# More fillers in TensorE's waits during the routing of a mixture-of-experts block

## The chip, the cores and the metric

The kernel runs on one core of one Trainium2 chip. A core has TensorE (PE: products and transposes, writing to PSUM), VectorE (DVE), ScalarE (ACT), GpSimd (POOL) and SyncE (SP, which issues most of the transfers here). The metric is the device time of one execution in microseconds (us); the profile gives, for one execution, the span from the first to the last instruction. TensorE's clock has two levels here, 1.2 and 2.4 GHz; the profile prints the granted clock as a share of the higher one, 0.50 or 1.00, or a value between for a stretch in which it changed.

## The reference

One layer of an encoder over 1024 tokens of width 1024: a convolution mixer, and then a mixture of experts whose routing is where the change lies. Cut to that part:

```python
def hier_moe(h, w_rg, b_rg, w_re, b_re, w_gate, w_up, w_down):
    lg = xt @ w_rg + b_rg                       # 4 groups
    g_idx = argmax(lg); g_prob = softmax(lg)[g_idx]
    le = (xt @ w_re + b_re)[group g_idx]        # 8 experts in the group
    top_l, top_i = lax.top_k(le, 2)
    weight = g_prob * softmax(top_l)
    expert = g_idx * 8 + top_i
    order = argsort(expert); counts = bincount(expert, length=32)
    padded = ceil(counts / 128) * 128
    dest = pstart[e_sorted] + rank              # a row for each (token, expert)
    tok_buf[dest] = t_sorted; w_buf[dest] = w_sorted
    blk_e = searchsorted(pend, arange(n_blocks) * 128)
    yb = (silu(xb @ w_gate[e]) * (xb @ w_up[e])) @ w_down[e]     # per block of 128 rows
    out = zeros.at[tok_buf].add(yb * w_buf)
```

## The kernel before

Every fp32 product of the large stages is split into a high and a low part and done as three products of 512 columns (lines 1619 to 1621). After the mixer, TensorE takes the router's products for the last tokens (L1816, 36 columns each) and the program enters the routing, in which VectorE does a long chain of small steps and TensorE helps with a few narrow products:

- VectorE finds group and experts of the tokens (from `DVE_AT["routing"]` to `DVE_AT["mask"]`, 27 steps), and gives `s_mask`. TensorE then makes the rank of each token within its expert (L1853 to L1855, `s_rank`).
- VectorE makes the blocks of each expert (`s_nb`); TensorE sums them to starts (L1858, L1859, `s_start`, `s_pend`).
- VectorE makes the place of each (token, choice) pair: the steps from `DVE_AT["places"]` on, ten up to `rowf` (L1451), two more to `DVE_AT["one_hot"]`, and for each choice k a one-hot matrix `oh_r` (L1456, `s_ohr`).
- `tokens_of_rows(k)` (L1864) turns the one-hots into the token of each row, eight products for each k. From them VectorE makes `idx_all` (L1469, L1470, `s_pos`), with which GpSimd gathers the first rows `xg`. `weights_of_rows` (L1872) does the same for the weights, 16 fp32 products of 48 columns; the first ten stand ahead of the gathered rows in TensorE's order, the last six behind the transposes of the first gathered block.
- The expert stage: for each block of 128 rows, TensorE transposes the gathered rows (L1893), ScalarE and VectorE split them into `xT_hi` and `xT_lo` (L1493), and TensorE does gate, up and down products. The weights come by DMA to `e_raw`; ScalarE makes `e_hi` (L915, L921), and VectorE `e_lo` (L1485, L1489). A buffer of `e_raw` is loaded again when its `e_lo` is done, and `e_hi` is written again when TensorE has used the chunk (`gu_used`). TensorE's order is written out by hand; it takes its products in that order.

A filler is a product that nobody reads: `ones` times a part of `rows`, 256 columns, into a part of PSUM that is free then. `fill_along(first, last, every)` puts one at each `every`-th VectorE step of a stretch: TensorE waits for that step's count on `dv` and then issues the filler.

Of the kernel before, what the change touches and what calls it, by code (L numbers as in the profile page):

```python
# [33 lines left out]
P = 128  # L34
# [38 lines left out]
def encoder_block(nc, x, c, w_ada, b_ada, g_norm1, w_in, conv_a, w_a_out, conv_b, b_conv_b, ln_g, ln_b,  # L73
# [17 lines left out]
    with ExitStack() as ctx:  # L91
# [86 lines left out]
        def rt(name, shape, dtype=F32):  # L178
            n = int(np.prod(shape[1:])) * 4
            t = at(name, ro[0], shape, dtype)  # L180
            ro[0] += (n + 31) // 32 * 32
            assert ro[0] <= oS + T4
            return t
# [13 lines left out]
        mask = rt("mask", [P, NT, NE])  # L197
# [211 lines left out]
        def _(sp):  # L409
# [44 lines left out]
            def load_slab(n):  # L454
                slot, _, before = slab_turn(n)
                sp.wait_ge(w_lo_done, before + 1 + CREDIT_SLAB)
                sp.dma_start(raw3[:, slot], slab_out(n)).then_inc(wr_full[slot], 16)
# [19 lines left out]
            for j in range(KT):  # L477
                sp.wait_ge(sp_g[1], 16 * (j + 1))
                load_tile(sp, M_GB + 2 * j, d_g[1][j * P:(j + 1) * P, :])
                sp.wait_ge(sp_ma, 16 * (j + 1))  # L480
                load_tile(sp, M_GB + 2 * j + 1, d_ma[j * P:(j + 1) * P, :])
                if j < KT - 3:
                    load_slab(n0 + KT + 3 + j)
                else:
                    k = j - (KT - 3)
                    slot, _, before = slab_turn(WO_SLAB + k)
                    sp.wait_ge(w_lo_done, before + 1 + CREDIT_SLAB)
                    sp.dma_start(wo_raw(k), w_o[k * P:(k + 1) * P, :]).then_inc(wr_full[slot], 16)
# [1125 lines left out]
        def _(pe):  # L1614
# [47 lines left out]
            for q in range(2):  # L1662
                pe.wait_ge(s_macc, q + 1)
                for k in range(KT):
                    n = (4 + q) * KT + k
# [168 lines left out]
            def filler(n, width):  # L1834

                for _ in range(n):
                    t.matmul(ps[:, 0, H:H + width], ones[:], rows[:, GT2, 0:width], start=True, stop=True)

            def fill_along(first, last, every):

                for value in range(DVE_AT[first] + 1, DVE_AT[last] - every, every):
                    pe.wait_ge(dv, value)
                    filler(1, 2 * P)
# [2 lines left out]
            router(NT - 2)  # L1846
            router(NT - 1)
            pe.wait_ge(s_h2Tc, NT)
            fill_along("routing", "mask", 4)

            pe.wait_ge(s_mask, 1)
            pe.wait_ge(ev2, KT + NT)
# [1 line left out]
            t.matmul(ps[:, 0, 0:NT * NE], ones[:], cum[:, 0:NT, :].rearrange("p i e -> p (i e)"), start=False, stop=True)  # L1854
            t.matmul(ps[0:NE, 1, 0:1], cum[:, NT, :], ones[:, 0:1], start=True, stop=True).then_inc(s_rank, 1)  # L1855

            pe.wait_ge(s_nb, 1)
            t.matmul(ps[:, 3, 0:NE], nb_b[:], tri[0:NE, 0:NE], start=True, stop=True).then_inc(s_start, 1)  # L1858
            t.matmul(ps[0:NE, 3, H:H + 1], tri_i[0:NE, 0:NE], nb_e[:], start=True, stop=True).then_inc(s_pend, 1)  # L1859

            def tokens_of_rows(k):

                for i in range(NT):
                    last = t.matmul(ps[:, 2, 0:NBLK], oh_r[:, k, i, :], inv_t[:, k, 0, i, :],  # L1864
                                    start=(k == 0 and i == 0), stop=(k == 1 and i == NT - 1))
                return last

            def weights_of_rows(first, end):

                for n in range(first, end):  # L1870
                    k, i = n // NT, n % NT
                    last = t.matmul(ps[:, 3, H // 2:H // 2 + NBLK], oh_r[:, k, i, :].bitcast(F32), inv_b[:, k, 1, i, :],  # L1872
                                    start=(n == 0), stop=(n == 2 * NT - 1))
                return last

            fill_along("places", "one_hot", 4)
            for k in range(2):
                pe.wait_ge(s_ohr, k + 1)
                last = tokens_of_rows(k)
            last.then_inc(s_inv, 1)  # L1880
            pe.wait_ge(s_cmp, 1)
            t.matmul(ps[0:1, 1, H:H + NBLK + 1], ones[0:NE, 0:1], cmp_b[:], start=True, stop=True).then_inc(s_tabp, 1)
            pe.wait_ge(s_ohr, 3)
            weights_of_rows(0, 10)


            pe.wait_ge(s_pos, 1)
# [130 lines left out]
```

## Time and profile before

| what | value |
|---|---|
| time, median of 3 runs | 1623.97 us (1623.68 to 1624.56) |
| the profiled execution: its time, its span | 1624.82 us, 1623.2 us |
| TensorE busy | 1566.9 us, 97% of the span |
| VectorE busy | 1334.0 us, 82% |
| ScalarE busy | 689.4 us, 42% |
| data moved | 352.61 MB, mean 217 GB/s |

The busy time of TensorE is that of pipelined products, whose ends are modelled. The granted clock averages 0.984 over the span. An fp32 product that isn't split shows as two records, one of a split product as one.

### The profile page before, as it was taken

The numbers are of one execution on the slowest core, as the hardware profiler recorded it, in microseconds if no ns is written. First come the engines' busy times: TensorE is split into PE (matmuls) and PEld (weight loads), VectorE is DVE, ScalarE is ACT, GpSimd is POOL, SyncE is SP. The second block draws the span as 40 slices with busy tenths as digits, with TensorE's granted clock in tenths as the row PEclk, the third lists the DMA queues.
The fourth block names the chain that finished last, engine by engine and source line by source line (L and its number), as shares of the span: only waits on it lengthen the run. The fifth ranks groups of instructions, "written<-read, shape, count | busy, mean of one in ns | idle before, by whom it ended". The sixth has DMA issues, their size and how long they took to land.

```text
span 1623.2 us, 21209 instructions
## 1 busy us (share of the span) xinstructions
PE 1566.9 (97%) x7099; PEld 1296.7 (80%) x7099; DVE 1334.0 (82%) x1159; ACT 689.4 (42%) x583; POOL 309.1 (19%) x218
## 2 busy tenths in 40 slices
PE   6999999999999999999999998999999999999993
PEld 6888888888888888868888876788888888888882
DVE  5687869697978788789456468999999999999986
ACT  6501110111111010347222124877777777777763
POOL 1000000000000000000000002366334334433432
PEclk9999999999999999999999997999999999999997
DMA  9223323232323241744453345999999999999975
GB/s 353 92 77 106 104 78 116 81 113 91 116 65 116 65 136 35 231 143 143 156 189 126 118 185 212 378 381 387 393 366 377 375 380 391 377 390 386 374 267 223
DMA packets 167938, 352.61 MB, mean 217 GB/s; under 512 B 17473, under 2 KB 91225, under 8 KB 167894
## 3 DMA queue, kind: packets, MB, share of 16 engines
q1 hardware_dynamic: 150836, 309.57, 52.2%
q0 software_dynamic: 16992, 42.32, 8.6%
q8 instruction: 25, 0.41, 0.1%
q10 hardware_dynamic: 67, 0.17, 0.0%
q14 instruction: 18, 0.14, 0.0%
HBM read 324.90 MB, written 46.67 MB: 229 GB/s over the span
## 4 chain that ended last, share of the span: by engine, by line
PE 91%; DVE 5%; DMA 1%; ACT 1%; issue 1%; ACTq 0%; POOLq 0%; POOL 0%; DVEq 0%; SPq 0%
PE ps L1619 28%; PE ps L1621 28%; PE ps L1620 28%; PE ps L1893 2%; DVE conv_acc_b L1204 1%; PE ps L1898 1%; PE ps L1635 1%; PE ps L1643 1%; PE ps L1816 1%; DVE B_lo L1290 1%; PE ps L1727 0%; PE ps L1666 0%; DMA prow<-in_ln_conv_b_dram 0%; PE ps L1800 0%; DVE f_o L1585 0%
## 5 line engine op out<-in xcount | busy, mean ns | idle before, releaser
L1619 PE MATMUL ps<-A_hi,w_hi 128*128 128x512 f32 x1024 | 400.0, 391 | 1.6 <-DVE A_lo L1139 1.6
L1620 PE MATMUL ps<-A_lo,w_hi 128*128 128x512 f32 x1024 | 399.0, 390 | 0.0
L1621 PE MATMUL ps<-A_hi,w_lo 128*128 128x512 f32 x1024 | 398.9, 390 | 0.0
L1485 DVE TENSOR_TENSOR e_lo<-e_raw,e_hi 128x2048 fp32r<-128x2048 f32 x132 | 301.3, 2291 | 11.4 <-ACT e_hi L915 11.3
L1204 DVE SCALAR_TENSOR_TENSOR conv_acc_b<-glu,colc,conv_acc_b 128x1024 f32<-128x1024 f32 x232 | 298.0, 1285 | 10.2 <-DVE rows L1189 0.6
L915 ACT CAST e_hi<-e_raw 128x2048 fp32r<-128x2048 f32 x132 | 252.6, 1917 | 43.9 <-PE ps L1621 43.9
L1619 PEld LDWEIGHTS ps<-A_hi,w_hi 128*128 128x128 f32 x1024 | 192.7, 188 | 42.7 <-issue 2.7
L1620 PEld LDWEIGHTS ps<-A_lo,w_hi 128*128 128x128 f32 x1024 | 192.7, 188 | 40.4 <-issue 0.5
L1621 PEld LDWEIGHTS ps<-A_hi,w_lo 128*128 128x128 f32 x1024 | 192.7, 188 | 40.1
L1619 PE MATMUL ps<-e_hi,xT_hi 128*128 128x512 f32 x528 | 213.1, 404 | 0.0
L1621 PE MATMUL ps<-e_hi,xT_lo 128*128 128x512 f32 x528 | 207.4, 393 | 0.0
L1620 PE MATMUL ps<-e_lo,xT_hi 128*128 128x512 f32 x528 | 206.8, 392 | 0.0
L1489 DVE TENSOR_TENSOR e_lo<-e_raw,e_hi 128x2048 fp32r<-128x2048 f32 x64 | 146.1, 2284 | 0.0
L663 POOL DMA_INDIRECT d_x<-y_sb,s_idx x31 | 85.9, 2772 | 301.1 <-DVE y_sb L1510 272.5
L1056 DVE TENSOR_TENSOR w_lo<-w_raw,w_hi 128x1024 fp32r<-128x1024 f32 x72 | 90.0, 1251 | 61.9 <-ACT w_hi L773 58.6
L921 ACT CAST e_hi<-e_raw 128x2048 fp32r<-128x2048 f32 x64 | 122.7, 1920 | 42.1 <-PE ps L1621 41.7
L773 ACT CAST w_hi<-w_raw 128x1024 fp32r<-128x1024 f32 x72 | 73.6, 1049 | 153.5 <-PE ps L1621 153.5
L1621 PEld LDWEIGHTS ps<-e_hi,xT_lo 128*128 128x128 f32 x528 | 99.7, 189 | 21.8
L1619 PEld LDWEIGHTS ps<-e_hi,xT_hi 128*128 128x128 f32 x528 | 100.3, 190 | 18.8
L1620 PEld LDWEIGHTS ps<-e_lo,xT_hi 128*128 128x128 f32 x528 | 100.2, 190 | 19.0
L1619 PE MATMUL ps<-e_hi,hT_hi 128*128 128x512 f32 x264 | 104.7, 397 | 3.0 <-DVE hT_lo L1504 3.0
L1621 PE MATMUL ps<-e_hi,hT_lo 128*128 128x512 f32 x264 | 104.2, 395 | 0.0
(309 smaller groups left out, 2035.2 us busy)
## 6 DMA issues: line engine op xcount, KB each, us to landing
e_raw<-in_w_gate_dram SPq DMA_DIRECT2D x132, 512.0 KB, 5.8
e_raw<-in_w_up_dram SPq DMA_DIRECT2D x132, 512.0 KB, 7.3
e_raw<-in_w_down_dram SPq DMA_DIRECT2D x66, 1024.0 KB, 7.3
w_raw<-in_w_in_dram SPq DMA_DIRECT2D x56, 512.0 KB, 4.4
stream<-in_w_ada_dram SPq DMA_DIRECT2D x36, 512.0 KB, 5.6
xn<-in_x_dram SPq DMA_DIRECT2D x8, 512.0 KB, 12.6
ada_a<-in_w_ada_dram SPq DMA_DIRECT2D x8, 512.0 KB, 11.4
d_short<-conv_acc_a POOLq DMA_DIRECT2D x8, 512.0 KB, 4.1
```

The source lines that it names most:

```text
L663: g.indirect_dma_start(d_x1, bass.IndirectOffsetOnAxis(ap=idx_ap, axis=0), rows_ap, None, bounds_check=S - 1, oob_is_err=False, compute_op ...
L773: a.copy(w_hi[:, slot, :], w_raw[:, slot, :]).then_inc(w_hi_done, 1)
L915: a.copy(e_hi[:, q, :], e_raw[:, q, :]).then_inc(gu_hi, 1)
L921: a.copy(e_hi[:, 4 + q, :], e_raw[:, 4 + q, :]).then_inc(d_hi, 1)
L1056: v.tensor_tensor(w_lo[:, slot, :], w_raw[:, slot, :], w_hi[:, slot, :].bitcast(F32), ALU.subtract).then_inc(w_lo_done, 1)
L1204: lstep(v.scalar_tensor_tensor(conv_acc_b[:], glu[:, t:t + S], w, conv_acc_b[:], ALU.mult, ALU.add))
L1485: v.tensor_tensor(e_lo[:, q, :], e_raw[:, q, :], e_hi[:, q, :].bitcast(F32), ALU.subtract).then_inc(gu_lo, 1)
L1489: v.tensor_tensor(e_lo[:, 4 + q, :], e_raw[:, 4 + q, :], e_hi[:, 4 + q, :].bitcast(F32), ALU.subtract).then_inc(d_lo, 1)
L1619: t.matmul(dst, st_hi, mv_hi, start=first, stop=False)
L1620: t.matmul(dst, st_hi, mv_lo, start=False, stop=False)
L1621: return t.matmul(dst, st_lo, mv_hi, start=False, stop=last)
L1893: last = t.transpose(ps[:, bank, k * P:(k + 1) * P], cols_k, ident[:])
```

## The change

The change adds fillers to TensorE's order and nothing else; the other engines keep their instructions and order. Two stand ahead of the routing steps, the fillers along the routing come at every third VectorE step rather than every fourth, four come after the rank's products, one at each VectorE step of the places up to `rowf`, two between the token products of k=0 and k=1, and one behind each two of the first ten weight products.

```diff
             pe.wait_ge(s_h2Tc, NT)
-            fill_along("routing", "mask", 4)
+            filler(2, 2 * P)
+            fill_along("routing", "mask", 3)
...
             t.matmul(ps[0:NE, 1, 0:1], cum[:, NT, :], ones[:, 0:1], start=True, stop=True).then_inc(s_rank, 1)

+            filler(4, 2 * P)
             pe.wait_ge(s_nb, 1)
...
-            fill_along("places", "one_hot", 4)
+            fill_along("places", "one_hot", 1)
             for k in range(2):
                 pe.wait_ge(s_ohr, k + 1)
                 last = tokens_of_rows(k)
+                if k == 0:
+                    filler(2, 2 * P)
             last.then_inc(s_inv, 1)
...
             pe.wait_ge(s_ohr, 3)
-            weights_of_rows(0, 10)
+            for n in range(0, 10, 2):
+                weights_of_rows(n, n + 2)
+                filler(1, 2 * P)
```

TensorE's order from the last router product to the token products, before (L1837 is a filler, L1853 to L1855 the rank, L1858 and L1859 the starts, L1864 the tokens of rows, both choices in one row):

```order
L1816 MATMUL ps<-w_r_104,x1T_last 128x36 x8
L1837 MATMUL ps<-rows,ones 128x256 x6
L1853 MATMUL ps<-mask,tri 128x256
L1854 MATMUL ps<-cum,ones 128x256
L1855 MATMUL ps<-ones,cum 32x1
L1858 MATMUL ps<-tri,nb_b 128x32
L1859 MATMUL ps<-nb_e,tri_i 32x1
L1837 MATMUL ps<-rows,ones 128x256 x2
L1864 MATMUL ps<-inv_t,oh_r 128x48 x16
```

The same place of TensorE's order now (the lines of the later products have moved by one and two):

```order
L1816 MATMUL ps<-w_r_104,x1T_last 128x36 x8
L1837 MATMUL ps<-rows,ones 128x256 x10
L1854 MATMUL ps<-mask,tri 128x256
L1855 MATMUL ps<-cum,ones 128x256
L1856 MATMUL ps<-ones,cum 32x1
L1837 MATMUL ps<-rows,ones 128x256 x4
L1860 MATMUL ps<-tri,nb_b 128x32
L1861 MATMUL ps<-nb_e,tri_i 32x1
L1837 MATMUL ps<-rows,ones 128x256 x10
L1866 MATMUL ps<-inv_t,oh_r 128x48 x8
L1837 MATMUL ps<-rows,ones 128x256 x2
```

The six fillers along the routing have become ten, there are four where none was behind the rank, ten where two were along the places, and two stand between the token products. Behind these, from the product of the expert table to the transposes of the first gathered rows, TensorE's order before is this:

```order
L1882 MATMUL ps<-cmp_b,ones 1x49
L1872 MATMUL ps<-inv_b,oh_r 128x48 x10
L1924 TENSOR_LOAD tab
L1924 ISA x2
L1925 TENSOR_LOAD tab
L1925 ISA x2
L1893 MATMUL ps<-ident,xg 128x128 x8
L1872 MATMUL ps<-inv_b,oh_r 128x48 x6
```

And now the beginning of the same place:

```order
L1886 MATMUL ps<-cmp_b,ones 1x49
L1874 MATMUL ps<-inv_b,oh_r 128x48 x2
L1837 MATMUL ps<-rows,ones 128x256
L1874 MATMUL ps<-inv_b,oh_r 128x48 x2
L1837 MATMUL ps<-rows,ones 128x256
```

The pair of weight products and filler comes five times; the loads of the table, the transposes and the last six weight products follow as before.

## Rows read from the trace of the kernel before

**Rows 1.** The page's chain that ended last, shares of the span by engine.

```profile
PE 91%; DVE 5%; DMA 1%; ACT 1%; issue 1%; ACTq 0%; POOLq 0%; POOL 0%; DVEq 0%; SPq 0%
```

**Rows 2.** Expert stage's stretch: length; busy PE, PEld, DVE, ACT, POOL; clock, DMA, GB/s.

```profile
1100.00:1200.00 100.00, 100.00 (x471) 83.03 (x471) 98.68 (x64) 74.46 (x50) 44.53 (x24) 1.00 1.02 387
```

**Rows 3.** The same view, stretches of 2 us in the routing.

```profile
964.00:966.00 2.00, 1.92 (x16) 1.81 (x16) 1.76 (x5) 1.28 (x1) 0.00 (x0) 1.00 0.97 281
966.00:968.00 2.00, 0.00 (x0) 0.00 (x0) 1.93 (x5) 0.00 (x0) 0.23 (x1) 0.52 1.02 408
...
974.00:976.00 2.00, 1.28 (x6) 0.82 (x6) 1.71 (x5) 1.99 (x3) 1.23 (x1) 1.00 1.01 414
...
980.00:982.00 2.00, 1.21 (x2) 0.50 (x2) 1.79 (x7) 1.57 (x1) 0.00 (x0) 0.50 0.00 0
...
1002.00:1004.00 2.00, 2.00 (x7) 1.58 (x6) 0.32 (x2) 0.57 (x1) 0.00 (x0) 0.59 0.97 358
```

**Rows 4.** TensorE's timeline (start, duration, line, records, idle before) in the routing.

```profile
968.16 5.49 PE L1837 MATMUL ps<-rows,ones 128*128 128x256 f32 x12 [2.23 <-DVE gsm L1358]
974.56 0.70 PE L1853 MATMUL ps<-mask,tri 128*128 128x256 f32 x2 [0.92 <-DVEq L1421]
975.10 0.59 PE L1854 MATMUL ps<-cum,ones 128*128 128x256 f32 x2
...
978.28 0.40 PE L1858 MATMUL ps<-tri,nb_b 32*128 32x32 f32 x2 [2.43 <-DVEq L1436]
...
984.52 1.90 PE L1864 MATMUL ps<-inv_t,oh_r 128*128 128x48 f32 x8 [2.51 <-DVE oh_r L1456]
986.85 1.90 PE L1864 MATMUL ps<-inv_t,oh_r 128*128 128x48 f32 x8 [0.42 <-DVE oh_r L1456]
988.68 0.32 PE L1882 MATMUL ps<-cmp_b,ones 32*1 32x49 f32 x2
988.93 4.50 PE L1872 MATMUL ps<-inv_b,oh_r 128*128 128x48 f32 x20
993.51 1.98 PE L1893 MATMUL ps<-ident,xg 128*128 128x128 f32 x8
995.29 2.63 PE L1872 MATMUL ps<-inv_b,oh_r 128*128 128x48 f32 x12
```

**Rows 5.** TensorE's timeline at the first expert block, one record a row.

```profile
997.85 0.80 PE L1619 MATMUL ps<-e_hi,xT_hi 128*128 128x512 f32 x1
...
1003.56 0.43 PE L1620 MATMUL ps<-e_lo,xT_hi 128*128 128x512 f32 x1
...
1006.15 1.11 PE L1893 MATMUL ps<-ident,xg 128*128 128x128 f32 x8
1007.01 0.48 PE L1619 MATMUL ps<-e_hi,xT_hi 128*128 128x512 f32 x1
...
1012.56 1.11 PE L1893 MATMUL ps<-ident,xg 128*128 128x128 f32 x8
```

**Rows 6.** VectorE's timeline in the same time, and one row of ScalarE's.

```profile
981.85 0.17 DVE L1451 SCALAR_TENSOR_TENSOR rowf<-blkf,posf 128x16 f32<-128x16 f32 x1
...
990.57 4.49 DVE L1485 TENSOR_TENSOR e_lo<-e_raw,e_hi 128x2048 fp32r<-128x2048 f32 x2 [0.17 <-issue]
996.57 1.23 DVE L1493 TENSOR_TENSOR xT_lo<-ps,xT_hi 128x1024 fp32r<-128x1024 f32 x1 [1.51 <-ACT xT_hi L925]
...
1005.38 2.29 DVE L1485 TENSOR_TENSOR e_lo<-e_raw,e_hi 128x2048 fp32r<-128x2048 f32 x1 [3.06 <-ACT e_hi L915]
...
1003.43 1.91 ACT L915 CAST e_hi<-e_raw 128x2048 fp32r<-128x2048 f32 x1 [6.89 <-PE ps L1621]
```

**Rows 7.** TensorE's timeline at the program's start, products of a filler's shape.

```profile
43.24 1.20 PE L1649 MATMUL ps<-xn,ident 128*128 128x256 f32 x2
...
50.92 2.05 PE L1649 MATMUL ps<-xn,ident 128*128 128x256 f32 x4
```

**Rows 8.** The page's DMA issues: each KB, median us to landing.

```profile
e_raw<-in_w_up_dram SPq DMA_DIRECT2D x132, 512.0 KB, 7.3
```

## The prediction

> **What bounds the kernel now.** I read the chain that ended last first: 91% of it is TensorE, 5% VectorE, 1% DMA [rows 1]. Nothing is worth much that doesn't let TensorE do its products sooner or faster. Then the expert stage in stretches: TensorE is busy in all 100.00 of 100 us and VectorE in 98.68, with the clock at 1.00 [rows 2]. That stage is a fixed amount of TensorE work (with VectorE almost as full), so a start that is earlier by x ends it earlier by x, if the first turns can follow.
>
> What is left is the routing, between the last router product and the first products of the experts. The stretches of 2 us show the granted clock there [rows 3]. TensorE is busy with the router's 36-column products up to 966 at 1.00 (2.4 GHz); in the next stretch it does nothing and the clock is 0.52, that is, at the lower level (0.50, 1.2 GHz) almost from the start. By 974:976, behind six fillers that took from 968.16 to 973.65 [rows 4], it is 1.00. Then TensorE has little: the wide products of the rank end at 975.10 + 0.59 = 975.7 (a small one ends just behind, at 975.8) and the next begins at 978.28, and in 980:982 the clock is back at 0.50. It stays there over the products of tokens and weights and rises only in 1002:1004 (0.59), after 5.7 us of dense 512-column products.
>
> The TensorE rows of that stretch [rows 4] give what the lower level costs. The eight token products of k=1 take 988.68 - 986.85 = 1.83 us (the next product, of the table, stands at 988.68); the first 20 records of the weights take 4.50; the eight transposes of the first gathered rows 995.29 - 993.51 = 1.78. The experts' first products [rows 5]: 13 records from 997.85 to 1003.56, 0.44 each; the first 24 need 1006.15 - 997.85 = 8.30 us, the next 24, at 1.00, 1012.56 - 1007.01 = 5.55. Eight transposes at 1.00 take 1007.01 - 1006.15 = 0.86, which is 0.483 of 1.78; I use that ratio for the narrow products.
>
> Who waits for whom: the token products of k=1 are on the path, since VectorE needs them for the row indices, which start the gather. Behind the transposes stands xT_lo, which ends at 996.57 + 1.23 = 997.80, just before the dense products begin. Later VectorE idles 3.06 us for e_hi, and ScalarE, which makes e_hi, waits 6.89 us for TensorE [rows 6]. So in the first expert block VectorE has slack and TensorE has none.
>
> **The change, part by part.** The order has 31 fillers in place of 8. A filler is one fp32 product with 256 columns in two records. At the half pace such a product costs 2.05 - 1.20 = 0.85 us, from two products and one of the same shape at the program's start [rows 7], which I take for half pace, the dearer reading. At full pace it is between 0.43, half of that, and 0.54, the step from the mask product to the next of the same width [rows 4].
>
> Two fillers ahead of the routing, and eight along it instead of six. Six fillers, one per four steps, took 5.49 us [rows 4], so a step is some 0.23 and one filler per three steps comes each 0.7 us. At half pace eight take 6.8 us from 968.16, up to 975.0, half a microsecond past the mask (974.56); but VectorE's first use of the rank comes only after its weight steps, and the rank's products could end 1 us later than 975.8 unseen. With the clock up before the last of them, as now, they end by about 974. Cost: nothing.
>
> Four fillers behind the rank's products: 975.8 + 4 x (0.43 to 0.54) = 977.5 to 978.0, and the next product was ready at 978.28. Cover 0.3 to 0.8 us at full clock; at half, 979.2, 0.9 late.
>
> Ten fillers along the places, up to rowf, which ends at 981.85 + 0.17 = 982.02 [rows 6]. The first six come at VectorE's pace, some 0.45; the last four one behind another, to 983.4 to 984.0. The token products of k=0 start at 984.52: nothing, with 0.5 us of cover. At half pace ten take 8.5 us from 979.0 and would end 3 us late.
>
> Two fillers between the token products: 984.52 + 0.88 + (0.86 to 1.08) = 986.3 to 986.5, against 986.85: nothing at full clock, but at half 984.52 + 1.83 + 1.7 = 988.05, 1.2 late.
>
> Five among the first ten weight products. At full clock these take 4.50 x 0.483 = 2.17 and the fillers 2.15 to 2.7, together 4.3 to 4.9.
>
> The sum, if the clock stays at 1.00 from 974 on:
> 1. Tokens of k=1: 1.83 x 0.483 = 0.88, so 0.95 saved (bounds 0, at half clock, and 0.95). Row indices, gather, table and the first two e_lo come 0.95 earlier; the gathered rows are there at 992.55, not 993.5.
> 2. Weights with fillers start at 988.93 - 0.95 = 987.98 and end between 992.3 and 992.9; the transposes start at 992.6 (bounds 992.55 and 992.9) and end 1.11 later [rows 5], at 993.7, against 995.49. From there to the dense products it took 997.85 - 995.49 = 2.36: 996.05. VectorE's two e_lo end at 990.57 + 4.49 - 0.95 = 994.1, in time; the last weights end at about 994.7. So the dense products start 1.8 us earlier (1.5 to 1.85).
> 3. The first 24 dense products run at 5.55 instead of 8.30: 2.75.
>
> Sum 4.55 us (4.25 to 4.6 if all holds). For carrying it on: ScalarE's e_hi of the second block follows TensorE at once and VectorE had 3.06 us idle ahead of it, so the chain of VectorE that delays the second block moves with TensorE.
>
> The profiled execution took 1624.82 (span 1623.2 and 1.6 around it): 1624.82 - 4.55 = 1620.3. It lies 0.85 above the median of the three runs, 1623.97, against which it would be 1619.4. How many dense products run slowly is a part of the scatter of before, and it goes away with the change, so I stay near the first: 1620.1, 0.24% under the median. What a measurement of this kernel can tell from no change is about 0.2%, 3.25 us: 1620.7.
> On that scatter the Trainium skill, "TensorE: Matmul & The Clock Gate" (What's actually happening), says that the moment of the rise isn't tied to the program and that one kernel showed 6, 11 or 14 slow products; the trace here has 13, of one execution only. [...]
>
> **The rivals.**
> *The clock falls all the same, and the fillers stand in the way.* The weakest place is between 983.5 and 988: there TensorE does only 16 narrow products, two fillers and about a microsecond of nothing. The clock fell in 966:968 behind narrow products that kept TensorE busy all the time [rows 3], which speaks for it; that it stayed at 1.00 over 974:976 with 1.28 us of work in 2 speaks against it. If it falls there, the tokens gain nothing and the ten weights with five fillers take 4.50 + 5 x 0.85 = 8.75 from 988.93, to 997.7. The transposes start 4.2 us late, and the rest is as before: 1624.8 + 4.2 = 1629, or 1626 if the clock comes back on the way. It decides when the clock is at 0.50 as the first weights begin: five fillers then cost 4.25 us where 0.1 is free.
> The Trainium skill, same page (Step-by-step: what each phase is for), says that only weight loads are pulled ahead and products stay in program order; by that rule a filler at half pace delays every product behind it, which gives the same 1629. No row of before shows a late product behind a filler.
> *It holds until the gather and falls in the wait for xT_lo*, where TensorE has 12 narrow records and about 1.3 us of nothing (994.7 to 996.05). Then only steps 1 and 2 stay, and the dense products start slow again: 1624.8 - 1.8 = 1623.0; 1621.5 if the slow stretch is short.
> *Gain given back to data or VectorE.* The reloads of gate and up go out when e_lo is done, 0.95 earlier, but are wanted some 4.6 earlier. The median landing is 7.3 us [rows 8]: from 994.1 - 2.2 = 991.9 that is 999.2, wanted at 996.05 + 2.8 = 998.85. A few tenths to 1.5 late; most of it goes into VectorE's 3.06. 1620.5 to 1622.
>
> **How the numbers follow.** Clock holds all through: 0.62, time 1620.1, its own range 1619.3 to 1621.0. Falls among tokens or weights: 0.17, 1626 to 1629. Falls before the dense products: 0.11, 1621.5 to 1623. Given back: 0.10, 1620.5 to 1622. The range 1618.8 to 1624.6 takes in all but the second and a little below the first. Faster by over 0.2% (under 1620.7): four fifths of the first and a third of the last, 0.53. Slower by over 0.2% (over 1627.2): most of the second with the clock not coming back, and I put it at 0.14. Within: 0.33.
>
> **What would show it.** Right: the clock at 1.00 in every stretch from 974 to 1006; token products of k=1 in about 0.9 us; the first dense product 1.8 us earlier and 24 of them in about 5.55; VectorE's 3.06 us before e_lo much shorter or all shifted; TensorE busy 100 of 100 us from 1100 on as now. Wrong: 0.50 anywhere from 984 to 998, with weights and fillers up to 997; or full clock, but ScalarE's e_hi waiting for the DMA of e_raw.

## The result: 1627.2 us, slower by 0.18%

| | before | changed |
|---|---|---|
| median of 13 executions | 1623.9 us (1623.16 to 1626.01) | 1627.17 us (1624.64 to 1628.57) |
| ratio to before, 95% interval | | 1.0018 (1.0010 to 1.0027) |
| the profiled execution | 1624.82 us, span 1623.2 | 1627.17 us, span 1625.5 |

A second timing (c1 below) gave 1.0019 (1.0010 to 1.0028). It is slower by a little less than the 0.2% that the prediction set as its line, and both intervals exclude a ratio of 1. The forecast was 1620.1, with 1618.8 to 1624.6 as its range: the time went the other way, to where the first rival had put it (1626 to 1629). In two of the timings below (e6 and e8) one execution was disturbed and took thousands of microseconds; it stands in no range, count or median given here.

The expert stage is what it was [rows 2]: TensorE busy throughout, VectorE almost.

```profile
1100.00:1200.00 100.00, 100.00 (x470) 83.09 (x469) 98.68 (x63) 74.38 (x51) 40.14 (x23) 1.00 1.02 385
```

The stretches of the routing in the changed kernel, columns as in [rows 3]. In this execution everything lies 1.4 us later from the router on (below).

```profile
974.00:976.00 2.00, 1.14 (x5) 0.34 (x4) 1.64 (x7) 1.97 (x5) 0.00 (x0) 1.00 1.02 418
980.00:982.00 2.00, 1.81 (x10) 1.32 (x10) 1.41 (x4) 2.00 (x2) 0.00 (x0) 1.00 0.04 16
986.00:988.00 2.00, 1.70 (x12) 1.57 (x12) 1.93 (x4) 0.00 (x0) 0.00 (x0) 1.00 0.00 0
988.00:990.00 2.00, 1.57 (x12) 1.05 (x10) 1.74 (x6) 0.00 (x0) 0.00 (x0) 1.00 0.00 0
990.00:992.00 2.00, 1.51 (x9) 1.40 (x9) 1.60 (x9) 0.00 (x0) 0.06 (x1) 0.82 0.00 0
992.00:994.00 2.00, 2.00 (x9) 1.82 (x8) 1.83 (x2) 0.00 (x0) 1.70 (x2) 0.50 0.16 35
998.00:1000.00 2.00, 2.00 (x10) 1.74 (x9) 0.00 (x0) 0.00 (x0) 0.00 (x0) 0.50 1.04 406
1000.00:1002.00 2.00, 2.00 (x14) 2.00 (x12) 0.52 (x1) 1.01 (x1) 0.68 (x2) 0.62 0.94 352
```

The clock, at 0.50 from 980 on in before, is in this execution held at 1.00 over the places and both token products. It falls inside 990:992 (0.82: at about 991.3), during the first filler behind the first two weight products. TensorE's timeline shows what stood there, and what it cost (a number in brackets is the idle time before, with what ended it):

```profile
980.74 4.71 PE L1837 MATMUL ps<-rows,ones 128*128 128x256 f32 x20
986.30 1.07 PE L1866 MATMUL ps<-inv_t,oh_r 128*128 128x48 f32 x8 [0.86 <-DVE oh_r L1456]
987.22 1.11 PE L1837 MATMUL ps<-rows,ones 128*128 128x256 f32 x4
988.63 1.07 PE L1866 MATMUL ps<-inv_t,oh_r 128*128 128x48 f32 x8 [0.30 <-DVE oh_r L1456]
989.63 0.24 PE L1886 MATMUL ps<-cmp_b,ones 32*1 32x49 f32 x2
990.49 0.65 PE L1874 MATMUL ps<-inv_b,oh_r 128*128 128x48 f32 x4 [0.62 <-DVEq L1467]
990.97 0.90 PE L1837 MATMUL ps<-rows,ones 128*128 128x256 f32 x2
991.66 0.93 PE L1874 MATMUL ps<-inv_b,oh_r 128*128 128x48 f32 x4
992.38 1.19 PE L1837 MATMUL ps<-rows,ones 128*128 128x256 f32 x2
...
998.48 1.92 PE L1899 MATMUL ps<-ident,xg 128*128 128x128 f32 x8
1000.19 2.07 PE L1874 MATMUL ps<-inv_b,oh_r 128*128 128x48 f32 x12
1002.76 0.50 PE L1619 MATMUL ps<-e_hi,xT_hi 128*128 128x512 f32 x1 [0.50 <-DVE xT_lo L1493]
```

Up to the tokens every group of fillers ends in its wait, as the sum had it (the ten along the places at 985.45, the tokens of k=0 start at 986.30). From the places to the weights TensorE had 0.86, 0.30 and 0.62 us of idle, two fillers and only narrow products; then the clock is down, and two weight products and a filler take 1.71 us (0.72 + 0.99 in the chain below). Weights and fillers take 998.48 - 990.49 = 8.0 us where 4.3 to 4.9 were reckoned, and the transposes stand behind them. The chain that ended last shows the fillers on the path; these are its pieces in that stretch (start, length, work):

```profile
992.59 0.99 PE ps L1837 x2
993.57 0.72 PE ps L1874 x4
994.29 0.99 PE ps L1837 x2
995.28 0.72 PE ps L1874 x4
996.00 0.99 PE ps L1837 x2
996.99 0.72 PE ps L1874 x4
997.71 0.99 PE ps L1837 x2
998.69 1.72 PE ps L1899 x8
```

To compare executions apart from what happens ahead of the router, I count from the start of the last router product, 963.95 in the trace of before and 965.38 here:

```profile
963.95 1.98 PE L1816 MATMUL ps<-w_r,x1T_last 128*128 128x36 f32 x16
```

```profile
965.38 1.98 PE L1816 MATMUL ps<-w_r,x1T_last 128*128 128x36 f32 x16
```

| kernel | to the first transposes | to the dense products | first 24 of these | to the third transposes |
|---|---|---|---|---|
| before | 29.56 | 33.90 | 8.30 | 48.61 |
| changed | 33.10 | 37.38 | 5.58 | 49.40 |
| changed, second trace (c1) | 33.68 | 37.96 | 5.59 | 49.98 |
| e1, no fillers among the weights | 29.08 | 33.42 | 7.04 | 46.88 |
| e2, only these | 33.74 | 38.01 | 6.82 | 51.26 |
| e3, four more in the gaps | 29.25 | 32.83 | 5.59 | 44.86 |
| e4, routing and rank only | 29.48 | 33.82 | 6.92 | 47.15 |
| e5, denser | 28.99 | 32.57 | 5.59 | 44.60 |
| e6, one behind the table | 33.79 | 38.07 | 6.92 | 51.43 |
| e7, as e3, none among the weights | 29.54 | 35.23 | 6.44 | 48.10 |
| e8, as e3 without the last two | 33.93 | 38.21 | 8.29 | 52.93 |
| e9, as e5, half as wide among the weights | 29.39 | 32.98 | 5.57 | 44.98 |

In the changed kernel the transposes come 3.5 us late and the dense products 3.5 late; then the first 24 take 5.58 instead of 8.30, since the clock has come back at 1001.5 (0.62 in 1000:1002), and of the 3.5 only 0.8 are left. The other 1.4 of the difference between the two traced spans lie ahead of the router, in code that is the same; c1's last router product starts at 963.54, so that is scatter. In all the traces it starts between 962.82 and 965.38.

The medians differ by 3.3 us, and no single trace shows just that. To the third transposes the kernels with a lost clock and no added fillers among the weights (before, e1, e4, e7) need 46.9 to 48.6 us, the two traces of the change 49.4 and 50.0, and executions in which the clock was still down at the dense products (e2, e6, e8) 51.3 to 52.9. So how much the fillers among the weights cost depends on when the clock came back.

### The profile page after: what moved, and what is told of

Same layout as the page of the kernel before. It is cut to its first block, busy times and chain, and to the rows that moved or that the text cites. A ratio compares the mean times of both kernels' runs of the same rounds, so it can differ in the third digit from the quotient of the medians.

```text
span 1625.5 us, 21300 instructions
## 1 busy us (share of the span) xinstructions
PE 1573.4 (97%) x7145; PEld 1301.1 (80%) x7145; DVE 1334.4 (82%) x1159; ACT 687.8 (42%) x583; POOL 304.0 (19%) x218
## 4 chain that ended last, share of the span: by engine, by line
PE 89%; DVE 6%; DMA 1%; ACT 1%; issue 1%; ACTq 0%; POOLq 0%; DVEq 0%; POOL 0%; SPq 0%
PE ps L1619 27%; PE ps L1621 27%; PE ps L1620 27%; PE ps L1899 2%; DVE conv_acc_b L1204 1%; PE ps L1904 1%; PE ps L1635 1%; PE ps L1643 1%; PE ps L1816 1%; DVE B_lo L1290 1%; DMA stream<-d_short 1%; DVE e_lo L1485 0%; PE ps L1727 0%; DMA prow<-in_ln_conv_b_dram 0%; PE ps L1666 0%
```

## The experiments

Theory A is the first rival of the prediction: the clock falls among tokens and weights, and the five fillers among the weights, at half pace, delay the transposes. Theory B: a filler costs by standing in TensorE's order, at any clock and in any group.

**e1: no fillers among the weights.**

```diff
-            for n in range(0, 10, 2):
-                weights_of_rows(n, n + 2)
-                filler(1, 2 * P)
+            weights_of_rows(0, 10)
```

> The change without the five fillers among the first ten weight products; everything else of it stays. Theory A (the clock falls as the weights begin, and the five fillers at half pace delay the transposes of the gathered rows): the loss of the change goes away, 1623.0 to 1624.2, ratio to before 0.999 to 1.000; in the trace the ten weights take 4.5 us at 0.50 and the transposes start within 0.3 us of the landing. Theory B (the fillers cost by standing in TensorE's order at any clock, at the rank, the places and the tokens too): 26 of 31 are still there and most of the loss of 3.3 us stays, 1626 or more.

Measured: ratio 1.0001 (0.9992 to 1.0010), median 1624.97 (before took 1624.19 on that chip). The clock falls in this trace as well, during the tokens of k=1, and the ten weights run at half pace:

```profile
987.66 1.77 PE L1866 MATMUL ps<-inv_t,oh_r 128*128 128x48 f32 x8 [0.29 <-DVE oh_r L1456]
989.36 0.32 PE L1886 MATMUL ps<-cmp_b,ones 32*1 32x49 f32 x2
989.61 4.50 PE L1874 MATMUL ps<-inv_b,oh_r 128*128 128x48 f32 x20
994.04 1.98 PE L1897 MATMUL ps<-ident,xg 128*128 128x128 f32 x8
```

This is theory A's result: the whole loss goes with these five. The weights alone, at half pace, end at about 994.1, and the transposes start there, at about the distance from the router that they have in before (29.08 against 29.56). Theory B, which had 1626 or more, is out.

**e2: only the fillers among the weights, in the kernel before.**

```diff
-            weights_of_rows(0, 10)
+            for n in range(0, 10, 2):
+                weights_of_rows(n, n + 2)
+                filler(1, 2 * P)
```

> The kernel before with the five fillers among the weights alone. There the clock was at 0.50 at the weights (980 to 1003), so by theory A the five cost their full 0.85 us each and hit the path: + 3.5 to + 5 us, 1627.5 to 1629. By theory B five of the 23 new fillers cost a fifth of 3.3: + 0.7 us, 1624.6.

Measured: ratio 1.0027 (1.0018 to 1.0036), 4.4 us by that ratio, median 1628.92, as theory A had it. The transposes come 4.2 us later than in before (33.74 against 29.56), which is what the rival had worked out.

**e4: of the change, only routing and rank.**

```diff
-            fill_along("places", "one_hot", 1)
+            fill_along("places", "one_hot", 4)
...
-                if k == 0:
-                    filler(2, 2 * P)
...
-            for n in range(0, 10, 2):
-                weights_of_rows(n, n + 2)
-                filler(1, 2 * P)
+            weights_of_rows(0, 10)
```

> Of the change only the fillers ahead of and along the routing and behind the rank (two, eight, four); places, tokens and weights as before. Theory A: these lie in waits, so no change, 1623.5 to 1624.3. Theory B: eight of 23 new fillers, + 1.1 us, 1625.

Measured: ratio 1.0001 (0.9993 to 1.0010), median 1624.55. These fillers cost nothing, and alone they bring nothing.

**e3: four more, where the changed kernel's trace shows idle.**

```diff
             fill_along("places", "one_hot", 1)
+            filler(1, 2 * P)
...
             t.matmul(ps[0:1, 1, H:H + NBLK + 1], ones[0:NE, 0:1], cmp_b[:], start=True, stop=True).then_inc(s_tabp, 1)
+            filler(1, 2 * P)
             pe.wait_ge(s_ohr, 3)
...
             weights_of_rows(10, 2 * NT).then_inc(s_inv, 1)
+            filler(2, 2 * P)
```

> The change with four more fillers where its trace shows TensorE idle: one ahead of the tokens of k=0 (idle 0.86 us), one behind the table product (idle 0.62), two behind the last six weights (idle 0.50). Theory A: if they keep the clock at 1.00 through the weights and into the dense products, the dense products start at the same distance from the router's last product as in before or 0.5 us earlier, and 24 of them take 5.5 us, not 8.3: 1620.5 to 1622. If the clock falls all the same, 1627 to 1629. Theory B: four more fillers cost 0.5 us more than the change, 1627.7.

Measured: ratio 0.9991 (0.9981 to 1.0002), median 1622.09. Ten of twelve executions take 1620.34 to 1623.41, two 1627.17 and 1629.88. The traced one is of the first kind: the clock is at 1.00 through the weights, the transposes start at about the same distance as in before (29.25 against 29.56), the dense products 1.1 us earlier, and 24 of them take 5.59. So fewer fillers (e1) only took the loss away, and more of them give a little, where the clock holds; that e3 is faster than before isn't shown, since its interval reaches 1.0002. The two late executions have no trace; that the clock was lost in them is read from their times.

**e5: two more, of half the width.**

```diff
             filler(1, 2 * P)
+            filler(1, P)
             for k in range(2):
...
                 if k == 0:
                     filler(2, 2 * P)
+                    filler(1, P)
```

> The fillers of e3, and two more of half the width (128 columns, 0.21 us at full clock) in what was left idle there: one ahead of the tokens of k=0 (idle 0.42 us), one between the two token products (idle 0.30). Theory A (the clock falls where TensorE has little wide work between the places and the weights, in more executions the less of it there is): the executions of 1627 and 1630 that e3 still had become fewer, median 1621 to 1622, ratio to before 0.998. If the two are already dear (they stand ahead of the tokens): 0.1 to 0.2 us later than e3 in the executions that hold.

Measured: ratio 0.9985 (0.9976 to 0.9994), median 1622.57, a little over the expected, all eleven executions within 1620.69 to 1623.19. It beats before, by 0.15%; the change was not timed beside it. Its TensorE timeline, to be read beside that of the changed kernel:

```profile
977.26 5.36 PE L1837 MATMUL ps<-rows,ones 128*128 128x256 f32 x24
982.82 1.07 PE L1866 MATMUL ps<-inv_t,oh_r 128*128 128x48 f32 x8 [0.20 <-DVE oh_r L1456]
983.74 1.33 PE L1837 MATMUL ps<-rows,ones 128*128 128x256 f32 x6
985.14 1.07 PE L1866 MATMUL ps<-inv_t,oh_r 128*128 128x48 f32 x8
986.15 0.24 PE L1889 MATMUL ps<-cmp_b,ones 32*1 32x49 f32 x2
986.32 0.70 PE L1837 MATMUL ps<-rows,ones 128*128 128x256 f32 x2
987.01 0.65 PE L1874 MATMUL ps<-inv_b,oh_r 128*128 128x48 f32 x4
...
991.01 0.66 PE L1837 MATMUL ps<-rows,ones 128*128 128x256 f32 x2
991.81 1.22 PE L1903 MATMUL ps<-ident,xg 128*128 128x128 f32 x8
992.87 1.44 PE L1874 MATMUL ps<-inv_b,oh_r 128*128 128x48 f32 x12
994.14 1.09 PE L1837 MATMUL ps<-rows,ones 128*128 128x256 f32 x4
995.39 0.50 PE L1619 MATMUL ps<-e_hi,xT_hi 128*128 128x512 f32 x1 [0.16 <-DVE xT_lo L1493]
```

Idle of 0.86, 0.30 and 0.62 us has become 0.20 and twice too little to be shown. In this trace a pair of weights with its filler takes 0.88 us, and the five end as the rows land.

**e6: one filler behind the table product, the rest as in the change.**

```diff
             t.matmul(ps[0:1, 1, H:H + NBLK + 1], ones[0:NE, 0:1], cmp_b[:], start=True, stop=True).then_inc(s_tabp, 1)
+            filler(1, 2 * P)
             pe.wait_ge(s_ohr, 3)
```

> The change with one more filler, behind the table product, where its trace shows the clock fall after 0.62 us of idle. Theory A with that place as the one that decides: most executions hold through the weights, 1621 to 1623.5. If the place ahead of the tokens, or the wait for xT_lo, is needed as well, a mixture, median 1624 to 1627.

Measured: ratio 1.0006 (0.9994 to 1.0018), median 1625.98, a mixture with a gap: four executions at 1621.62 to 1622.03, seven at 1625.11 to 1631.01. The traced one is of the second kind, and its clock fell at about 988.6 (0.66 in 988:990), during the tokens of k=1 and ahead of the new filler at 989.06. By the times, one filler holds the clock in about a third of the executions. The gap ahead of the tokens seems to count too: e8, which has this filler and one in that gap, has eight of eleven within 1623.80, though with so few executions four against eight isn't clear of chance.

**e7: the fillers of e3 without those among the weights.** The edit is that of e1, on e3.

> The fillers of e3 without the five among the weights. Theory A: ten weight products of 48 columns alone, and the wait for the gathered rows behind them, don't keep the clock; it falls there, but nothing late is queued, so about as e1: 1623.5 to 1624.5. If the fillers among the weights aren't needed to keep the clock, as e3 without its slow executions: 1621.

Measured: ratio 1.0001 (0.9992 to 1.0010), median 1624.26. In the trace the clock falls in 990:992 (0.55: at about 990.2), while the ten weights are still being done, and ahead of the 1.88 us of waiting for the rows:

```profile
988.00:990.00 2.00, 2.00 (x17) 1.61 (x16) 1.60 (x10) 0.00 (x0) 0.15 (x1) 1.00 0.00 0
990.00:992.00 2.00, 1.28 (x8) 1.11 (x7) 1.83 (x2) 0.00 (x0) 1.70 (x2) 0.55 0.16 35
```

```profile
988.40 2.88 PE L1874 MATMUL ps<-inv_b,oh_r 128*128 128x48 f32 x20
```

So the wait for the rows, which theory A named beside the weights, wasn't needed for the fall. The fillers among the weights, which make the loss of the change, are also needed for the gain.

**e8: the fillers of e3 without the last two, ahead of the dense products.**

```diff
             weights_of_rows(10, 2 * NT).then_inc(s_inv, 1)
-            filler(2, 2 * P)
```

> The fillers of e3 without the two behind the last six weights, ahead of the dense products. If the clock falls in the wait for xT_lo (a rival of the prediction), the dense products start at 0.50 in a part of the executions and these take 2 to 2.7 us more than in e3: median 1622.5 to 1624.5. If not, as e3, 1621 to 1622.5.

Measured: ratio 0.9989 (0.9980 to 0.9999), median 1622.65; eight of eleven executions up to 1623.80, three at 1625.33 to 1630.46. As e3 within the intervals: whether the last two matter is not settled. The traced execution is the longest of these three, and there the clock fell during the tokens of k=1 (0.96 in 986:988, 0.50 after), long before the place of the two.

**e9: e5 with fillers of half the width among the weights.**

```diff
             for n in range(0, 10, 2):
                 weights_of_rows(n, n + 2)
-                filler(1, 2 * P)
+                filler(1, P)
```

> e5 with the five fillers among the weights half as wide (128 columns). If they still keep the clock: the weights end about 1 us earlier, which nothing waits for, so as e5, 1621.5 to 1622.8. If they don't: the clock falls there and the five cost 0.43 instead of 0.85 each, 2.1 in all, of which the wait for the gathered rows hides little: 1624.5 to 1626.5, or a mixture of both.

Measured: ratio 0.9987 (0.9978 to 0.9996), median 1622.63, all eleven within 1619.88 to 1623.71. c1, timed beside it on the same chip, has 1627.54. Half the work among the weights keeps the clock as well (1.00 in the trace, and by the times), and TensorE now waits 0.93 us for the rows, so the fillers there have cover again.

**c1: the change a second time.**

> The change as it is, a second time, for its scatter beside that of before on one chip and for a second trace. Theory A: no execution holds the clock up to the dense products, so none near 1621; they spread from about 1624 (the clock falls late, behind most of the fillers among the weights, or comes back before the dense products) to 1629 (it falls as the weights begin), median 1626.5 to 1627.5. In the trace the ten weights with their fillers take 7 to 8.8 us. If the slow first result was an upstream delay, as 1.4 us of it in that one trace, the median falls to 1625.

Measured: ratio 1.0019 (1.0010 to 1.0028), median 1627.54, eleven executions from 1625.31 to 1629.24. So the first result wasn't a matter of that trace's late router. With its thirteen none of 24 is under 1624.6, where most executions of e3, and all of e5 and e9, are. In this trace the clock fell earlier, in 986:988 (0.59); the tokens of k=1 took 1.90 us, and the transposes came 4.1 us later than in before.

## Why the prediction was wrong, step by step

**The step that failed is the premise of the sum**, "if the clock stays at 1.00 from 974 on", to which I gave 0.62. It stayed to 986 or 991 and not through the weights, in both traces and, by the times, in all 24 executions. The place had been named ("between 983.5 and 988"), with its two fillers and a microsecond of nothing; I took 974:976, with 1.28 us of work in 2 and the clock still at 1.00, for the nearer row. The experiments show that this row said too little. By the times, with one of the holes filled the clock held in four executions of eleven (e6), with two in eight of eleven (e8), with two more fillers behind the last weights in ten of twelve (e3), and with nearly all filled in every one (e5, e9). This sorting is a rough one, since before and e1 have single executions near 1622 as well; the clock itself is seen to hold in one trace each of e3, e5 and e9. The rival's price was right in its mechanism and size: transposes 4.2 us late by its sum, 3.5 and 4.1 in the two traces, 4.2 in e2. Two of its sizes were off and cancelled: two weights and a filler at half pace took 0.72 + 0.99 = 1.71 us, where the sum had 0.90 + 0.85 = 1.75. Its end, 1629, was a little high for the median; in both traces the clock came back behind fillers and transposes, before the dense products, and these took 2.7 us less than in before. The rival had that case as 1626.

**Step 1, the tokens of k=1** (0.95 saved), gave next to nothing even where the clock holds. The products did take 1.0 us in place of 1.83, but the next step of VectorE, `no_row`, also waits for VectorE's own work. In before it was released by the tokens, yet `inv_b`, the step ahead of it, had ended at 987.45 + 1.15 = 988.60 only, 0.19 us earlier:

```profile
987.45 1.15 DVE L1466 TENSOR_TENSOR inv_b<-inv_b,w_tok 128x384 f32<-128x384 f32 x2 [0.15 <-DVE cmp_b L1463]
988.79 0.21 DVE L1469 TENSOR_SCALAR no_row<-ps 128x48 f32<-128x48 f32 x1 [0.19 <-PE ps L1864]
```

In the changed kernel:

```profile
989.23 1.15 DVE L1466 TENSOR_TENSOR inv_b<-inv_b,w_tok 128x384 f32<-128x384 f32 x2 [0.15 <-DVE cmp_b L1463]
990.53 0.21 DVE L1469 TENSOR_SCALAR no_row<-ps 128x48 f32<-128x48 f32 x1 [0.16 <-DVE inv_b L1466]
```

The tokens are done at 989.6, and `no_row` starts at 990.53, 0.16 us behind `inv_b`. So of the 0.95 us some 0.03 could be had (0.19 - 0.16). From the start of these tokens to the transposes it takes 6.66 us in before and 6.67 in e5. The two steps of `inv_b` also hold back the weights, which wait for them 0.62 us. I had read who waits for whom at one end (the indices need the tokens) and not what else stood ahead on VectorE.

**Step 2** (dense products 1.8 us earlier): in e5, with the clock held, 33.90 - 32.57 = 1.3. Of this 0.57 is scatter from ahead of the tokens (those of k=0 start 20.00 us behind the last router product, in before 20.57, in e9 20.67), and 0.76 comes from the transposes to the dense products, where the sum had 0.9; what is missing is step 1. That weights and fillers at full pace fit ahead of the rows' landing was right (0.88 a pair, five pairs 4.4).

**Step 3** (24 dense products, 2.75 saved): 2.71 in e5, and in the changed kernel itself 2.72, since its clock was back in time.

Against the trace of before, e5 is 4.0 us earlier at the third transposes (48.61 - 44.60), 3.5 of it from steps 2 and 3, where the sum had 4.55. Against the medians the held clock is worth 2.4 us (0.0015 of 1624). The trace of before is one with a late rise: other kernels in which the clock was lost, and without fillers among the weights, need 46.9 to 48.1 to the third transposes. The prediction had that concern, and put a small part of it into the number.

**Fillers without cost** ahead of the tokens: right (e4, and e1 with all of them). **Data or VectorE giving it back**: not seen. From the third transposes to the end of the span it takes 610.6 us in before, 610.9 in e3 and 611.6 in e5; it is 611.6 in e1, e2 and e6 too, which gained nothing. **The fall in the wait for xT_lo**: not settled by e8.

What stays open: what exactly the clock wants. The traces show where it fell and what TensorE did ahead of that, not a rule.

## What to carry to other kernels

A product that nobody reads is free only at the clock for which its wait was reckoned. Where it stands ahead of work on the path, reckon it at half pace too, and keep it there only if the traces and times of that kernel show the clock up in every execution. Half measures are the worst case here: leaving out the fillers among the weights costs nothing (e1), a closed row gains 0.15% (e5), and the row with idle of 0.3 to 0.9 us in it loses 0.18%. Look at the scatter of a kernel of this sort as well as its median, since executions can fall into two groups. And before an earlier end is put into a sum, look at what else its reader waits for: the 0.03 us of step 1 stood in the trace of before.

## What the runs showed of the hardware that I hadn't expected

TensorE's busy share alone did not tell in these runs whether the clock stays or comes back. In e7 it fell with TensorE busy in all of 988 to 991.2. In e2 it was busy 2.00 of 2 us in stretches from 990 to 1004, with narrow weights, fillers and transposes, and stayed at 0.50 (columns as in [rows 3]):

```profile
990.00:992.00 2.00, 2.00 (x9) 1.74 (x9) 1.49 (x10) 0.00 (x0) 0.49 (x1) 0.50 0.03 8
996.00:998.00 2.00, 2.00 (x10) 1.82 (x9) 0.37 (x1) 0.00 (x0) 0.00 (x0) 0.50 0.97 363
1000.00:1002.00 2.00, 2.00 (x11) 2.00 (x11) 0.07 (x1) 1.01 (x1) 0.23 (x2) 0.50 0.69 262
1002.00:1004.00 2.00, 2.00 (x8) 1.81 (x9) 2.00 (x2) 0.00 (x0) 0.96 (x1) 0.50 0.18 31
```

The changed kernel, with the same work in the same order there, had it back at about 1001.5 (0.62 in 1000:1002).

By the times, the same program holds the clock in one execution and loses it in another (e6: four at 1621.6 to 1622.0, seven at 1625.1 to 1631.0, nothing between). The Trainium skill, "TensorE: Matmul & The Clock Gate" (What's actually happening), says of the rise at a kernel's start that its moment varies from run to run; here it is a fall in mid-kernel that came at different moments, at about 991.3 in one trace of the change and 986.4 in the other. The same page of the Trainium skill (HAM oscillation — how this bites in real kernels) has the clock fall when TensorE waits long between groups of products; in the changed kernel it fell with no gap over 0.86 us since the places began, so keeping gaps that short wasn't enough.
